# A hybrid decoder layer on eight cores: four stages in other forms, and nine low parts on VectorE

## The diff under test

- The key sums of the gated DeltaNet (k_squares, k_sums) are dropped: the grams of k are made before the norms and VectorE takes their diagonals. The gram, the bias rows and the own rows trade PSUM banks.
- The query projection gdnq holds the weights and streams the 68 tokens of each head, in place of holding the tokens and streaming 512 columns; its transposes (q_rows_T) are dropped.
- The stick-breaking key sums hold 32 columns of ones and stream the squares, are copied by ScalarE and transposed.
- The rows of the blocks (solve_rows) are spread by fp32r products of a high and a low part, in place of float32 ones.
- The low parts of the weight halves 0 to 8 (memory k and v, and the logits) are made by VectorE.

```diff
 SPLIT = 3
+VECTOR_LOW = 9
 GATE_OF = {"sb": 1, "mem": 2, "gdn": 0}
 BRANCHES = ["sb", "mem", "gdn"]
...
     step("q_scale")
-    step("k_squares")
     dense_to("gdnv")
     step("q_T")
-    step("k_sums")
+    step("gdn_gram", 0)
+    step("gdn_gram", 1)
     step("k_norms")
     step("gdn_diag")
...
     for j in range(2, H):
         step("conv_taps", H + j)
     dense_to("gate_sb")
-    step("q_rows_T")
 
 
...
-    step("gdn_gram", 0)
+    step("gdn_lower", 0)
     fill("sbk", 4)
     step("q_silu")
-    step("gdn_gram", 1)
+    step("gdn_lower", 1)
     fill("sbk", 2)
     fill("sbv", 4)
     step("own_gram")
...
+    step("sbk_sums_T")
     for n in range(2):
...
         ring = sb("ring", [P, RING, UNIT])
+        block_parts = passing("block_parts", [P, 11, UW], F32R)[:, 10, :]
         slab_G = sb("slab_G", [P, 19, UW])
 
         MIXER_ROWS = 22
+        spread_masks = passing("spread_masks", [P, BLOCK // H, H * P], F32R)
         mixers = sb("mixers", [P, MIXER_ROWS * UW])
...
+        k_squares = rk_sb
...
+        def low_done(half):
+
+            return ("low_vector", half + 1) if half < VECTOR_LOW else ("low", half + 1 - VECTOR_LOW)
+
         ctx_done = max(plan.pieces_of("sbv")) + 1
         mixers_done = sum(st[0] == "dense" for st in TIMELINE[:TIMELINE.index(("sb_out",))]) + 1
...
             slot_free[s] = unit["done"]
-            slot_after[s] = ("low", unit["split"]) if "split" in unit else ("piece_done", unit["done"])
+            slot_after[s] = low_done(unit["split"] - 1) if "split" in unit else ("piece_done", unit["done"])
...
-                if n >= len(HALVES):
+                if n < VECTOR_LOW or n >= len(HALVES):
                     return
                 h = HALVES[n]
...
-                    pe.wait_ge(S["low"], p["half"] + 1)
+                    signal, value = low_done(p["half"])
+                    pe.wait_ge(S[signal], value)
                 if p["first"] and p["use"] > 1:
...
-                    for kt in range(KT):
-                        ins = pe.matmul(bank[0:QIN, :], h_own[:, kt, :], unit_ap(p["units"][kt // kts], kts)[:, kt % kts, :],
-                                        start=kt == 0, stop=kt == KT - 1)
+                    for h in range(H):
+                        for kt in range(KT):
+                            w = unit_ap(p["units"][kt // kts], kts)[:, kt % kts, h * DH:(h + 1) * DH]
+                            ins = pe.matmul(bank[:, h * QIN:(h + 1) * QIN], w, h_own[:, kt, :], start=kt == 0,
+                                            stop=kt == KT - 1)
...
-                elif what == "k_sums":
-                    pe.wait_ge(S["k_squared"], 1)
-                    pe.wait_ge(S["norm_gained"], 2 * N_NORM)
-                    for t in range(TT):
-                        for h in range(H):
-                            ins = pe.matmul(pa[3][:, t * H + h:t * H + h + 1], squares[:, h, t * P:(t + 1) * P],
-                                            ones[:, 0:1], start=True, stop=True)
-                    ins.then_inc(S["head_summed"], 1)
-                elif what == "q_rows_T":
-                    wait_emptied(pe, "gdnq")
-                    pe.wait_ge(S["decay_made"], 4)
-                    for h in range(H):
-                        ins = pe.transpose(pa[2][:, h * QIN:(h + 1) * QIN], q_rows[:, h * DH:(h + 1) * DH], ident[0:QIN, 0:QIN])
-                    ins.then_inc(S["q_rows_T"], 1)
                 elif what == "q_sums":
-                    pe.wait_ge(S["q_made"], 3)
+                    pe.wait_ge(S["q_made"], H + 2)
                     wait_emptied(pe, "sbv", 3)
                     for h in range(H):
...
+                    for h in range(H):
+                        ins = pe.matmul(att[0][32 * h:32 * h + 32, :], ones[:, 0:32], squares[:, h, :], start=True, stop=True)
+                    ins.then_inc(S["head_summed"], 1)
+                elif what == "sbk_sums_T":
+                    pe.wait_ge(S["key_sums"], 1)
                     for t in range(TT):
-                        for h in range(H):
-                            ins = pe.matmul(att[0][:, t * H + h:t * H + h + 1], squares[:, h, t * P:(t + 1) * P],
-                                            ones[:, 0:1], start=True, stop=True)
+                        ins = pe.transpose(att[0][:, t * P:(t + 1) * P], key_sums[:, t * P:(t + 1) * P], ident)
                     ins.then_inc(S["head_summed"], 1)
                 elif what == "q_T":
...
-                    pe.wait_ge(S["q_made"], 1)
                     pe.wait_ge(S["gdn_diag"], 2)
                     for k in range(2):
-                        pe.matmul(pa[2 + k], same_chunk, bb_diag[:, half_tiles(k), :], start=True, stop=True)\
+                        pe.wait_ge(S["g_min"], k + 1)
+                        pe.matmul(pa[k], same_chunk, bb_diag[:, half_tiles(k), :], start=True, stop=True)\
                           .then_inc(S["g_rows"], 1)
                 elif what == "gdn_gram":
                     k = i[0]
-                    pe.wait_ge(S["g_min"], k + 1)
+                    pe.wait_ge(S["silu_done"], 1)
+                    pe.wait_ge(S["decay_made"], 3)
                     for n in range(TH // 2):
                         t, h = 2 * k + n // H, n % H
                         for e in range(2):
-                            ins = pe.matmul(pa[k][half_rows(e), n * CHUNK:(n + 1) * CHUNK], chunk_T(0, h, 2 * t + e),
+                            ins = pe.matmul(pa[2 + k][half_rows(e), n * CHUNK:(n + 1) * CHUNK], chunk_T(0, h, 2 * t + e),
                                             chunk_T(0, h, 2 * t + e), start=True, stop=True)
...
-                            ins = pe.matmul(pa[n % 4][:, r * 256:(r + 1) * 256], spread[row // 4][:, row % 4, :], blocks,
-                                            start=True, stop=True)
+                            for part in range(2):
+                                ins = pe.matmul(pa[n % 4][:, r * 256:(r + 1) * 256], spread[row // 4][:, row % 4, :],
+                                                block_parts[part], start=part == 0, stop=part == 1)
                         ins.then_inc(S["spread"], 1)
                 elif what == "gdn_kT":
...
                 elif stage == "gdnq":
-                    act.activation(q_rows, banks[bank][0:QIN, :], ACT.Copy).then_inc(bank_free[bank], 1)
+                    raw = src[:, 0:H * QIN].rearrange("p (h t) -> p h t", h=H)
+                    act.activation(q_raw, raw, ACT.Copy)
+                    for h in range(H):
+                        act.activation(q_y[:, h, :], raw[:, h, QIN - TOK:], ACT.Copy, scale=conv_c[:, CONV - 1, h:h + 1])\
+                           .then_inc(S["q_made"], 1)
+                    act.wait_ge(S["q_made"], H)
+                    act.sem_inc(bank_free[bank], 1)
                 elif stage == "sbk":
-                    act.wait_ge(S["head_summed"], 1)
+                    act.wait_ge(S["head_ready"], MT)
                     act.activation(sbk_T[:, j, :], src, ACT.Copy)
                     act.activation(squares[:, j, :], src, ACT.Square).then_inc(bank_free[bank], 1)
...
-                elif what == "k_squares":
-                    act.wait_ge(S["silu_done"], 1)
-                    act.wait_ge(S["head_ready"], MT)
-                    act.activation(squares, conv_kv[:, 0:H, :], ACT.Square).then_inc(S["k_squared"], 1)
-                elif what == "q_rows_T":
-                    act.wait_ge(S["q_rows_T"], 1)
-                    raw = pa[2][:, 0:H * QIN].rearrange("p (h t) -> p h t", h=H)
-                    act.activation(q_raw, raw, ACT.Copy)
-                    for h in range(H):
-                        ins = act.activation(q_y[:, h, :], raw[:, h, QIN - TOK:], ACT.Copy, scale=conv_c[:, CONV - 1, h:h + 1])
-                    ins.then_inc(S["q_made"], 1)
                 elif what == "q_silu":
...
+                        act.activation(gl[:, x::2, :], pa[x][:, 256:256 + TH].rearrange("p (t h) -> p t h", h=H), ACT.Exp)
                         ins = act.activation(pair_factors[:, :, x::2, :],
-                                             pa[2 + x][:, 320:344].rearrange("p (f t j) -> p f t j", f=3, j=2), ACT.Copy)
+                                             pa[x][:, 320:344].rearrange("p (f t j) -> p f t j", f=3, j=2), ACT.Copy)
                     ins.then_inc(S["g_pair_factors"], 1)
+                elif what == "sbk_sums":
+                    act.wait_ge(S["head_summed"], 1)
+                    act.activation(key_sums, att[0][:, :], ACT.Copy).then_inc(S["key_sums"], 1)
...
 
+            def low_part(n):
+                if n >= min(VECTOR_LOW, len(HALVES)):
+                    return
+                h = HALVES[n]
+                raw = slot_ap[slot_of[h["unit"]]][:, h["col"]:h["col"] + HALF]
+                dve.wait_ge(S["high"], n + 1)
+                high, low = w_hi[:, n % SPLIT, :], w_lo[:, n % SPLIT, :]
+                if h["stage"] == "ab":
+
```

(75 more changed lines are left out.)

## The program it belongs to

```python
h = rms_norm(x, norm1_g)
gdn_q|k|v, z, a, b, sb_q|k|v, mem_q, gates = split(h @ w_in)
# A: gated DeltaNet
q, k, v = split(silu(causal_dwconv(gdn_qkv, conv_w)))         # 4 taps
q, k = l2norm(q) * 128 ** -0.5, l2norm(k)                     # per head, 4 heads of 128
lower = where(strict, (beta * k) @ k.T * decay, 0)            # chunks of 64
t_inv = inverse(eye + lower); ...                             # then a recurrence over 8 chunks
# B: stick-breaking attention on rms_norm(sb_q), rms_norm(sb_k)
# C: softmax attention into rms_norm(mem) @ w_mem_kv
mix = sum(sigmoid(gate_i) * (branch_i @ w_br_i))
x += mix @ w_o
x += relu(rms_norm(x) @ w_up) ** 2 @ w_down
```

## Where the time went without the edit

| what | value |
|---|---|
| time, median of 3 runs | 387.19 us (386.29 to 398.72) |
| the profiled execution | 387.85 us, span 386.1 us on its slowest core (375.8 to 386.1) |
| busy | TensorE 338.3 us, VectorE 169.3, ScalarE 108.9, GpSimd 77.3 |
| low parts on GpSimd, 128x1024 | 24, mean 2432 ns |
| convolution taps on VectorE, 128x511 | 24, mean 1198 ns |
| VectorE busy, 40 to 60 us | 18.92 of 20 us |
| first product of the row stage (gdn_rows) | at 152.72 us |
| chain that ended last | TensorE 64%, DMA 20%, VectorE 6%, ScalarE 4%, GpSimd 3% |

### One profiled run, no edit

One profiled execution on the slowest core, in us unless ns is written; L12 is line 12 of the kernel. 1 busy time (PEld: TensorE's weight loads), 2 busy tenths in 40 slices (PEclk: granted clock), 3 DMA queues, 4 the chain that ended last, 5 costly groups with the idle time before them and its releaser, 6 DMA issues.

```text
span 386.1 us, 4752 instructions; the slowest of 8 cores (375.8 to 386.1 us)
## 1 busy us (share of the span) xinstructions
PE 338.3 (88%) x1936; PEld 204.9 (53%) x1936; DVE 169.3 (44%) x333; ACT 108.9 (28%) x195; POOL 77.3 (20%) x40
## 2 busy tenths in 40 slices
PE   0796787999999999999999999987978999999874
PEld 0585545655555566788886869845622333332211
DVE  0658993002933269989149155666351110000100
ACT  2356760414132313173136513251110010000000
POOL 1366861222222227138200020000000000000000
PEclk9999996999999999999999879999989888888888
DMA  7992382096968737403205999233399999999992
GB/s 195 329 306 94 114 238 86 22 296 223 307 239 281 246 126 197 132 0 110 109 0 150 302 340 335 76 109 110 89 300 326 344 340 340 341 349 349 343 323 65
DMA packets 12581, 82.86 MB, mean 215 GB/s; under 512 B 1552, under 2 KB 1680, under 8 KB 3216
## 3 DMA queue, kind: packets, MB, share of 16 engines
q1 hardware_dynamic: 12560, 82.57, 65.9%
HBM read 82.30 MB, written 0.26 MB: 214 GB/s over the span
## 4 chain that ended last, share of the span: by engine, by line
PE 64%; DMA 20%; DVE 6%; ACT 4%; POOL 3%; issue 2%; SPq 0%; DVEq 0%; ACTq 0%
PE dense L729 18%; DMA ring<-in_stream 9%; DMA mixers<-in_stream 9%; PE dense L654 7%; PE dense L655 7%; PE dense L656 7%; PE mixer L729 4%; PE mixer L745 3%; DMA small<-in_params 2%; POOL w_lo L616 2%; PE dense L701 2%; PE mixer L922 2%; PE dense L818 1%; PE mixer L940 1%; PE dense L828 1%
## 5 line engine op out<-in xcount | busy, mean ns | idle before, releaser
L616 POOL TENSOR_TENSOR w_lo<-ring,w_hi 128x1024 fp32r<-128x1024 f32 x24 | 58.3, 2432 | 98.4 <-ACT w_hi L1081 98.4
L729 PE MATMUL dense<-late_ring,slab_G 128*64 128x512 f32 x144 | 39.2, 687 | 4.7 <-DMA late_ring<-in_stream 4.4
L654 PE MATMUL dense<-hT,w_hi 128*128 128x512 f32 x96 | 40.5, 422 | 0.0
L655 PE MATMUL dense<-hT,w_hi 128*128 128x512 f32 x96 | 38.1, 397 | 0.0
L656 PE MATMUL dense<-hT,w_lo 128*128 128x512 f32 x96 | 38.1, 397 | 0.0
L1081 ACT ACTIVATE w_hi<-ring 128x1024 fp32r<-128x1024 f32 (+1 forms) x25 | 25.6, 1025 | 31.5 <-DMA ring<-in_stream 25.7
L1456 DVE SCALAR_TENSOR_TENSOR conv_kv<-mixers,small,conv_kv 128x511 f32<-128x511 f32 (+2 forms) x24 | 28.2, 1198 | 0.7 <-DVE mixers L1331 0.2
L729 PE MATMUL mixer<-ring,h_own 128*64 128x512 f32 x96 | 22.8, 602 | 4.3 <-DMA ring<-in_stream 3.6
L729 PEld LDWEIGHTS dense<-late_ring,slab_G 128*64 128x64 f32 x144 | 10.6, 151 | 29.4 <-issue 19.0
L729 PE MATMUL dense<-mixers,slab_G 128*64 128x512 f32 x88 | 24.0, 701 | 0.1
L654 PEld LDWEIGHTS dense<-hT,w_hi 128*128 128x128 f32 x96 | 18.6, 194 | 9.4 <-issue 5.6
(11 more groups left out here) (276 smaller groups left out, 532.0 us busy)
## 6 DMA issues: line engine op xcount, KB each, us to landing
ring<-in_stream SPq DMA_DIRECT2D x37, 1024.0 KB, 8.1
late_ring<-in_stream SPq DMA_DIRECT2D x25, 1024.0 KB, 23.4
mixers<-in_stream SPq DMA_DIRECT2D x11, 1024.0 KB, 26.6
slab_G<-in_x SPq DMA_DIRECT2D x4, 512.0 KB, 12.5
ring<-in_stream SPq DMA_DIRECT2D x3, 512.0 KB, 6.4
slab_G<-in_mem SPq DMA_DIRECT2D x2, 512.0 KB, 8.2
const<-in_consts SPq DMA_DIRECT2D x1, 648.0 KB, 16.6
x_own<-in_x SPq DMA_DIRECT2D x2, 128.0 KB, 18.8
```

The lines of the kernel that those rows point to most:

```text
L616: pool.tensor_tensor(low, raw, high.bitcast(F32), ALU.subtract).then_inc(S["low"], 1)
L654: pe.matmul(dst, lhs[0], rhs[0], start=first, stop=False)
L655: pe.matmul(dst, lhs[0], rhs[1], start=False, stop=False)
L729: ins = pe.matmul(bank[half_rows(half), 0:n], a, w[:, k, half * n:(half + 1) * n], start=first, stop=last)
```

## Measured

Change in run time: +4.8%.

The kernel became slower: 407.07 us (median of 10 runs, 403.9 to 413.27) for 387.65 us of before (10 runs), a ratio of 1.0475 with a 95% interval of 1.0411 to 1.0539.

A forecast was written before the change was run, and what follows sets the result against it. TensorE was taken to bound most of the kernel, ahead of a closing weight stream. Terms 3.4 + 3.5 + 2.5 - 3 = 6.4 us took 387.2 to 380.8 us, 8 times in 10 between 374.5 and 386.8.

The forecast's parts named there:

- The start: Memory stages: low parts on VectorE, 1.4 us for 2.4 us on GpSimd, shorten TensorE's 5.2 us of waits; 2.5 us gained.
- The row stage: TensorE waits inside it for VectorE's minimum, behind four sets of convolution taps, until near 156 us; 3 us given back.
- The rows of the blocks: Float32 products for the 16x16 blocks, 6.91 us, become rounded ones at half the time; 3.4 us saved.
- The key sums' 3.47 us: Key sums dropped, since the grams, only moved, give them on their diagonal; 3.47 us saved.
- the query projection: Its 6.94 us become 32 narrow products on 128x128 weights, sixteen of which take 3.47 us; even.
- The stick-breaking key sums: Their 5.05 us become four wide products, four transposes and a copy; even.
- the forecast's rule that a microsecond of TensorE moves the end one to one: Before the weight stream is released, TensorE time saved shortens the kernel equally, unless another engine fills it.
- The way to slower that the forecast named: VectorE's added low parts and diagonal sums delay norms and minimum beyond TensorE's savings; 391 us; slower by over 2%: 0.06.

The follow-up runs named there:

- The forms alone: The changed kernel with all low parts back on GpSimd, the four stages in their new forms: one undisturbed run of 391.47 us for 389.7 us.
- the rest filled: The changed kernel with 26 unused products ahead of the seventh weight half, keeping TensorE busy: one undisturbed run 395.68 us, median of all six 404.91 us.

## Review

### Why the prediction was wrong

The forecast was 380.8 us with a range up to 386.8 us; the kernel took 407.07 us, for 387.65 us of before. The main cause is the place of the low parts in VectorE's queue. With the nine low parts alone moved to VectorE and no stage changed, the kernel took 409.9 us for 390.68 us; with the stages changed and only six low parts moved, one undisturbed run took 391.95 us for 389.7 us; with all nine moved but the memory key norms placed after them, one run took 393.65 us for 392.0 us, on another chip. The loss of some 18 to 20 us has two parts. TensorE's rest for the seventh low part costs some 8 us by itself. The other part stands on cores that were granted 0.81 of full speed: in the execution profiled with the low parts alone moved, the four cores at 0.81 ended at 402.5 to 407.1 us and the four others at 383.0 to 394.5 us. What brings that clock is not shown.

- **The start, booked as 2.5 us gained, failed.** The forecast summed VectorE's busy time and the length of one low part (1.4 us forecast, 1.22 us measured), and took the wait as shorter by the difference. What counts is what stands ahead in the queue. The seventh low part stood behind the memory key norms, 5 us of VectorE's work (a sum, twelve small dependent operations, a scaling), and TensorE rested 6.40 us for it where it had rested 1.05 us for GpSimd. On a core at full clock the grams of k then began at 138.65 us, where before the key sums began 3.0 us earlier, at 135.64 us. Making a rest of 6.30 us in the kernel before, with GpSimd's low parts, gave 398.19 and 402.22 us for 392.0 us, about 8 us.
- **The granted clock was not in the forecast at all.** Soon after that stage, at about 56 us, cores 0 and 1 were granted 0.81, until about 216 us. Core 1 began the rows of the blocks at 210.63 us and core 5, at full clock, at 202.54 us. From 260 to 300 us, where TensorE rests often, core 1 had 0.70 and core 5 had 0.96, which put the stick-breaking output at 285.29 us for 271.17 us. Their spans are 402.1 and 386.0 us, and the slowest core is the metric. In the kernel before the low clock came after 280 us, with the DMA engines busy all the time (core 5 from 320 to 340 us: clock 0.81, DMA share 1.00). It cost little there: the four cores that had it ended at 375.8 to 386.1 us, the four others at 379.9 to 385.6 us.
- **The row stage, booked as 3 us given back, was mis-sized.** The mechanism was right: TensorE stood for VectorE's minimum (its first step in the row stage) behind the twelve convolution taps. The wait was 7.43 us, and the four records of the bias products then took 3.65 us for 1.88 us, at 1.2 GHz. The taps began at 145.67 us, where the forecast had 141, and took 17.8 us, not 14: the forecast took the mean of all 24, and those of v take nearly 1.5 us each, most of them while GpSimd is at work (145.90 to 159.13 us). From grams or key sums to the rows of the blocks the full-clock core took 63.9 us (138.65 to 202.54), for 57.7 us before (135.64 to 193.35), the 3.47 us of the dropped key sums already taken off. With the bias products moved six pieces later, and so no wait, the kernel took 401.1 us on a chip where the low parts alone took 410.0 us, both at the low clock.
- **The rows of the blocks, booked as 3.4 us saved, held:** 3.83 us for 6.91 us, 3.1 us saved. The key sums' 3.47 us went too, and the query projection took 7.36 us for 7.06 us, even as forecast, though TensorE then stood 1.44 us for ScalarE's copies of it, for 0.68 us before.
- **The stick-breaking key sums, booked as even, saved about 3 us:** 1.06, 0.39 and 0.66 us for 5.05 us. Here are the rows of core 5, wide products, query sums and transposes:

```profile
223.17 1.06 PE L815 MATMUL dense<-mixers,const 128*32 128x512 f32 x8
224.17 0.41 PE L807 MATMUL dense<-const,mixers 128*64 128x1 f32 x8
224.96 0.66 PE L820 MATMUL dense<-const,mixers 128*128 128x128 f32 x4 [0.39 <-ACT mixers L1202]
```

The four products of 512 columns took 1.06 us together. Two float32 products of 512 columns with 128 stationary columns took 1.72 us in the chain of before, so four one after another would take 3.4 us (an estimate from that row). The Trainium skill, page TensorEngine Tiling (Array Packing), section When to Use Tiling, gives 4 times column tiling for a stationary operand of 32 columns; in this trace it is some 3.2 times. The forecast's "even" left no room for it. From the start of the rows of the blocks to the inverse's first product (L951 before, L955 after) the core took 23.1 us for 29.3 us.

- **The sum.** On a full-clock core: 3.0 us late at the grams, 6.2 us lost to the row stage and what follows it, 6.3 us won back after 202 us: about 3 us late at the inverse and 2.0 us at the stick-breaking output. Nothing of it was left at this core's end (386.0 us for 386.1 us), so the forecast's rule that a microsecond of TensorE moves the end one to one did not hold there either: the stream's transfers came last. The forms alone came out even, 391.47 us for 389.7 us. The way to slower that the forecast named, added low parts that push later steps, was the right one; its 391 us had room neither for a rest that costs 8 us nor for the clock, and its chance of 0.06 was too low.

What stays open is what brings the 0.81. In the profiled executions it came early (60 to 140 us) only where VectorE made nine low parts: in five of six such executions, on two, four, eight, two and two cores, and in none of the five with six or none. So the rest is neither needed for it nor enough: with the rest filled, or nearly taken away by the order, it still came on two cores, and with the rest alone it did not come before 280 us. The nine low parts are not enough either, as the changed kernel, profiled on another chip, had 0.98 there on all eight cores. Nor are they always needed: one execution of the kernel before had a mean clock of 0.79 to 0.84 on four cores of a die, and took 418.6 us. It was not tried whether the cores' products begin closer together in time.

### What to carry to other kernels

An operation that moves to a faster engine takes its place in that engine's queue: read from the trace what will stand ahead of each one of them, not the engine's busy share, and put the producer of TensorE's next operand ahead of work that nobody waits for yet. A rest of TensorE can cost more than itself: after 6.40 us it went on at 1.2 GHz for some microseconds, after waits of 1.29 and 1.42 us on a full-clock core it did not. In a kernel on all cores look at the spans and clocks of all of them and measure on more than one chip: the same kernel was 4.8% slower on one and 1.9% on another.

### What the runs showed of the hardware

- The granted clock of 0.81 held two cores of a die for some 160 us while the other two ran at 0.98 to 1.00, and in another kernel all eight. Where not all had it, it came in pairs: cores 0 and 1, 2 and 3, 4 and 5, or 6 and 7. Dense products took 0.26 us apart for 0.23 us, by the steps of the chain of waits on cores 1 and 5.
- Some small VectorE operations ended only with the GpSimd low part beside them. In the kernel before, on core 5, an operation on 128x8 took 2.32 us and another 2.41 us, for 0.17 us of the same ones in the changed kernel, where GpSimd had no low part at the time. Each ends within 0.05 us of the end of a low part (46.70 and 51.06 us):

```profile
43.32 1.05 DVE L1314 TENSOR_SCALAR small<-small 128x8 f32<-128x8 f32 x1
44.41 2.32 DVE L1315 TENSOR_SCALAR small<-small 128x8 int32<-128x8 int32 x1
48.66 2.41 DVE L1320 SCALAR_TENSOR_TENSOR small<-small 128x8 f32<-128x8 f32 x1
...
41.51 5.19 POOL L616 TENSOR_TENSOR w_lo<-ring,w_hi 128x1024 fp32r<-128x1024 f32 x2
48.65 2.41 POOL L616 TENSOR_TENSOR w_lo<-ring,w_hi 128x1024 fp32r<-128x1024 f32 x1 [1.67 <-ACT w_hi L1081]
```

So the move did speed VectorE's other work up: the memory key norms took 4.95 us (42.13 to 47.08) for 10.3 us (42.02 to 52.32). Work off the critical path became faster while the operand on it came later.
